# Splitting the first output-projection block across the edge between two programs

**Profile.** The page is one execution under the profiler, slowest core; times in us unless marked ns, Lnnn a source line. Parts: engine busy times, 40 slices in busy tenths (PEclk is TensorE's granted clock), DMA queues, the critical chain, the costliest instruction groups (busy, mean ns, idle before and its releaser), DMA issues. The chain is left out here.

```text
span 1333.3 us, 18663 instructions
## 1 busy us (share of the span) xinstructions
PE 1281.1 (96%) x6804; PEld 805.5 (60%) x6804; DVE 628.9 (47%) x1051; ACT 397.6 (30%) x963; POOL 372.7 (28%) x417
## 2 busy tenths in 40 slices
PE   7999999899989999999999999999999999999996
PEld 6788888688869888995445554333333333333332
DVE  4234888688878888863122223622122122122225
ACT  4023635264535445452111123111111111111113
POOL 2256655465454746120100000710000000000011
PEclk9999999899999999999999999899999999999998
DMA  7793212122121212433226533499999999999996
GB/s 223 244 337 86 80 48 65 33 80 63 48 64 49 64 54 65 117 99 116 79 63 252 205 126 123 192 397 419 427 423 424 426 427 427 425 424 428 424 423 248
DMA packets 130854, 290.63 MB, mean 218 GB/s; under 512 B 6420, under 2 KB 109049, under 8 KB 112733
## 3 DMA queue, kind: packets, MB, share of 16 engines
q1 hardware_dynamic: 125168, 277.89, 55.0%
q0 software_dynamic: 3552, 8.20, 1.6%
q10 hardware_dynamic: 2061, 3.50, 0.8%
HBM read 269.32 MB, written 24.12 MB: 220 GB/s over the span
## 5 line engine op out<-in xcount | busy, mean ns | idle before, releaser
L2054 DVE TENSOR_SCALAR ee<-ee 128x256 f32<-128x256 f32 x32 | 9.6, 301 | 333.5 <-ACT ee L1941 333.5
L2033 POOL DMA_INDIRECT expert_out<-yy,row_at x30 | 29.4, 980 | 391.3 <-ACT yy L1927 391.3
L710 PE MATMUL bank<-h_sums,ring 128*128 128x256 f32 x384 | 91.1, 380 | 0.0
L710 PEld LDWEIGHTS bank<-h_sums,ring 128*128 128x128 f32 x384 | 71.9, 190 | 9.2
L710 PE MATMUL bank<-h_mix,weights_0lo 128*128 128x256 f32 x256 | 61.6, 395 | 8.3 <-issue 7.0
L1732 PE MATMUL bank<-x_rows,select 128*64 128x512 bf16 x416 | 62.8, 382 | 0.0
L710 PEld LDWEIGHTS bank<-h_mix,weights_0lo 128*128 128x128 f32 x256 | 49.7, 198 | 19.1 <-issue 12.5
L710 PE MATMUL bank<-h_sums,weights_0hi 128*128 128x256 f32 x256 | 60.5, 379 | 0.0
L720 PE MATMUL bank<-weights_0lo,h_mix 128*128 128x128 f32 x512 | 58.9, 276 | 0.0
L1328 PE MATMUL bank<-weights_2down,ring 128*128 128x512 f32 x128 | 57.1, 597 | 1.7 <-DVE weights_2down L1530 1.7
L1328 PE MATMUL bank<-x_rows,ring 128*128 128x512 f32 x128 | 55.2, 593 | 3.1 <-PEq L470 3.1
(11 more groups left out here) (379 smaller groups left out, 2624.1 us busy)
## 6 DMA issues: line engine op xcount, KB each, us to landing
weights_0lo<-in_w_gate_up SPq DMA_DIRECT2D x11, 2048.0 KB, 16.8
weights_0hi<-in_w_gate_up SPq DMA_DIRECT2D x11, 2048.0 KB, 21.2
weights_0down<-in_w_down SPq DMA_DIRECT2D x11, 2048.0 KB, 21.0
weights_1down<-in_w_down SPq DMA_DIRECT2D x11, 2048.0 KB, 22.5
weights_1lo<-in_w_gate_up SPq DMA_DIRECT2D x11, 2048.0 KB, 17.6
weights_1hi<-in_w_gate_up SPq DMA_DIRECT2D x11, 2048.0 KB, 22.0
weights_2lo<-in_w_gate_up SPq DMA_DIRECT2D x10, 2048.0 KB, 17.2
ring<-in_w_gate_up SPq DMA_DIRECT2D x10, 2048.0 KB, 21.6
```

What stands on the lines that cost most here:

```text
L710: mm = pe.matmul(bank[:, 0:HALF_T], w[:, k], h[:, k], start=(fresh and k == 0), stop=(k == HALF_K - 1), skip_group_check=True)
L2033: pool.indirect_dma_start(out=half_rows, out_offset=bass.IndirectOffsetOnAxis(ap=row_at[:, e:e + 1], axis=0), in_=yy[e % 2][:], in_offset= ...
L2054: st.link(dve.tensor_scalar(ee[q][:], ee[q][:], BIG, 1.0, ALU.min, ALU.add))
```

**Starting point.**

| what | value |
|---|---|
| median of 3 runs | 1335.07 us (1334.1 to 1337.45) |
| profiled execution | 1335.05 us, span 1333.3 us |
| PE busy | 1281.1 us, 96% of the span |
| DVE busy | 628.9 us, 47% |
| ACT busy | 397.6 us, 30% |
| PE clock granted, 606 to 830 us | 1.00 of full speed |
| PE busy, 606.0 to 613.8 us | 4.74 of 7.80 us |
| PE busy, 613.8 to 745 us | no idle of note (4.77 of 4.80 us, then all) |

**Reference program.**

```python
mix = sigmoid(g_a) * att + sigmoid(g_h) * hg       # [512, 1024]
x = x + mix @ w_out[l]
x = x + cross_attention(rms_norm(x, cross_norm[l]), memn, w_cq[l], w_ckv[l], w_co[l])
x = x + hierarchical_moe(rms_norm(x, ffn_norm[l]), w_router[l], b_router[l], w_gate_up[l], w_down[l])
```

**Change tried.** TensorE's mixer program gets one more piece at its end. It waits for the first slice of `w_out` and for the first seven slices of `mix`, and puts the first seven of block 0's eight matmuls into its bank. The cross program then starts with the eighth matmul alone, which uses the last slice of `mix`, and goes on with block 1.

```diff
                         memory_values(NB)
+                        first_out_block()
                         return
...
+                def first_out_block():
+                    pe.wait_ge(g["ring_landed"][0], 64)
+                    pe.wait_ge(fin, NJ)
+                    bank = before(NJ, NB + 1)
+                    for k in range(KC - 1):
+                        pe.matmul(bank[:], g["ring"][:, 0, k], mix[:, k], start=(k == 0), stop=False)
...
-            for n in range(KC):
+            dense_ks(0, mix, range(KC - 1, KC)).then_inc(mm_done, 1)
+            for n in range(1, KC):
                 dense(n, mix)
```

**After the run.** Run time stayed within half a per cent, down by 0.17%.

The changed kernel took 1333.87 us, median of 20 runs, against 1335.59 us of 20 runs before: ratio 0.9983, 95% interval 0.9975 to 0.9990, so 1.3 to 3.3 us faster. The profiled execution took 1334.63 us, with a span of 1332.9 us.

The account below looks back on a forecast made before the run. TensorE was taken to bound the kernel: 2.8 us gained, less some 1.2 us of block 2's wait and perhaps another microsecond, leaves 0.4 to 1.6 us. Forecast 1334.0 us, between 1331.0 and 1337.5; chance 0.90 of within 0.3%.

Parts of the forecast that it names:

- the step on the size of the gain: Whole kernel: after block 2's wait and a possible delay of x_t's load, 0.4 to 1.6 us of gain are left.
- TensorE's own sum: TensorE around the edge: 6.0 us less work behind it, 3.2 us more before it, a gain of about 2.8 us.
- the late edge delays the load of x_t: ScalarE issues this load only behind the edge, so it slips by 3.2 us and lands at about 625.1 us.
- block 2 then waits some 1.2 us: Projection: block 2 needs the bank freed by the first residual at about 625.9 us; TensorE comes at about 624.7 us.
- the fifth slice of w_out, released early: 512 KB load released at about 618 us, amid the load of x_t; may delay that by another microsecond.
- the gain passes on to the end: Behind the projection: TensorE is busy up to the routing, so the 0.4 to 1.6 us left reach the kernel's end.
- The strongest way to a slower end: Later x_t and colliding loads hold block 2 beyond 628 us, later prefetches slip: about 1339.5 us; over 0.3% slower, chance 0.05.
- the collision: Fifth slice of w_out loading at the same time as x_t behind the edge; may delay x_t by another microsecond.

**Why the prediction held in its number and missed part of the cause.**

The main cause of the gain is that TensorE no longer stands idle for 3.08 us in front of the edge, the point at which the programs of the cross phase begin. This pays in two ways. Work that was behind the edge is done in front of it: the stretch from VectorE's last write to mix to the last residual of the projection (its addition of a block to x_t) fell from 56.24 to 54.94 us, by 1.30 us. And filling the gap pays even where it saves no work: with three matmuls put into it as mere extra work, the stretch was 56.23 us, and the kernel took 1333.89 us against 1335.68 us before, ratio 0.9983 (0.9974 to 0.9992). The likely reason is TensorE's clock, which fell behind the open gap in two of four profiles and behind the filled gap in none of seven. How the gain divides between the two is not settled: the change itself measured 0.9983 (0.9975 to 0.9990) at first and 0.9970 (0.9958 to 0.9981), 2.5 to 5.6 us, when it was timed again on another set of runs.

- The forecast, 1334.0 us and most likely within 0.3% of before, held: 1333.87 us, and 0.17% faster. The number came out in part by luck: the step on the size of the gain failed, and the three runs that it started from had a median 0.5 us below that of the 20 runs before (1335.07 and 1335.59 us).
- The gain of TensorE's own sum, 2.8 us for seven matmuls in a gap of 3.08 us, was right. With the changed kernel's block 2 in a third bank, so that nothing waited behind the edge, the stretch was 53.46 us, 2.78 less than before.
- That the late edge delays the load of x_t, and that block 2 then waits some 1.2 us for the first residual, was right: it waited 1.25 us, and 1.48 us were lost in all (54.94 - 53.46). With only three matmuls moved, which fit into the gap, the edge came as before, block 2 did not wait, and the stretch was 53.65 us: in these profiles three matmuls gained more than seven did. The timed runs do not separate the two: on one chip, three matmuls gave 0.9962 (0.9946 to 0.9978) and seven 0.9970 (0.9958 to 0.9981).
- That the fifth slice of w_out, released early, might delay x_t by another microsecond was not borne out. (With that microsecond the prediction's own terms leave 2.8 - 1.2 - 1.0 = 0.6 us, not the 0.4 it names.) The load of x_t took 8.4 us instead of 8.1; with the slice held back until x_t had landed it took 8.8 us, and block 2 waited 1.73 us.
- That the gain passes on to the end was right in the main: cross-attention, routing and experts took the same within 0.01 us in the two profiles, and in timed runs on one chip the changed kernel and one that computes block 0 once more behind the edge, with the same filled gap, differed by 0.0037 of the time before, 4.9 us, where their stretches differed by 4.41 us. The end stage then gave back 0.63 us in one profile, in a store of expert rows of 7.57 us instead of 6.86.
- The step that failed is that only 0.4 to 1.6 us are left in all. The saved work, 1.30 us, lies in that range, but the gap's cost was taken from a single profile, in which the clock was 1.00 behind the gap, and the sum had no term for the clock. In two of four profiles with the gap open the clock fell to 0.50, the lower of its two levels (1.2 instead of 2.4 GHz), and the stretch was 57.92 us instead of 56.24: 1.68 us more. In seven profiles with the gap filled it stayed at 1.00 there. The 1.30 us and up to 1.68 us more make 1.3 to 3.0 us, against 1.3 to 3.3 us measured at first and 2.5 to 5.6 us the second time.
- The strongest way to a slower end, block 2 held beyond 628 us, did not come about: it began at 626.52 us.

The Trainium skill, TensorE: Matmul & The Clock Gate, section "What's actually happening", says that the array's slow clock is the default and activity releases it, and that the point at which the clock rises differs from run to run, as the monitor does not start with the kernel. The traces here show such a difference where the clock falls: the same idle time, 3.08 or 3.09 us, was followed by the lower clock in two executions and not in two others.

Open is how often the drop comes in the timed runs, and whether it is all that the filled gap prevents. Filling the gap alone gained 1.1 to 3.5 us (0.08 to 0.26% of 1335.68 us), and the middle of that lies above the 1.68 us of one drop. The mean granted clock rose by 0.0021, from 0.9913 to 0.9934, where one drop in every run would account for about 0.0013 (an estimate: 1.68 of 1335 us). The clock also falls elsewhere, in all eleven profiles between 826 and 850 us, in ten between 236 and 260 us and in seven between 360 and 400 us, where these kernels do not differ, and whether its falls there are linked to the gap was not shown. The mean clock is a weak sign by itself: the kernel with the new waits alone had 0.9918 against 0.9908 and was not faster clear of noise, 0.9997 (0.9987 to 1.0007).

**What to carry to other kernels.**

An idle stretch of TensorE in front of a phase edge can cost more than the work that would fit into it, as the clock may fall behind it; look at the granted clock behind each such gap in more than one profile before pricing it. Move into the gap only what fits: a piece that outlasts it holds back the edge and every load issued behind the edge (in the stretch of one profile each, seven matmuls lost 1.48 us of their 2.78 and three kept all of their 2.59). When timed runs beat the stage that was shortened, run a kernel that fills the gap with extra work, to tell the clock from the work.

**What the runs showed of the hardware.**

- A gap of 3.08 us between dense matmuls was followed by a fall of the granted clock from 1.00 to 0.50 in two of four executions, for a loss of 1.68 us each time; with 2.7 us of matmuls in the gap, leaving 0.51 us idle at the edge, it stayed at 1.00 in both executions profiled.
- The load of x_t, 2 MB, took 7.9 us (with the block computed twice), 8.1 us (before), 8.4 us (changed) and 8.8 us (with the competing slice held back): a spread as large as the effect expected of the collision.
- Among the 20 runs of the changed kernel the time ranged from 1330.43 us at a granted clock of 0.995 to 1336.76 us at 0.990.
